# Partition-major layout of the experts' row buffers in HBM

**Trace summary.** One profiled execution on the slowest core, in us unless ns is written; L12 is line 12 of the kernel. 1 busy time (PEld: TensorE's weight loads), 2 busy tenths in 40 slices (PEclk: granted clock), 3 DMA queues, 4 the chain that ended last, 5 costly groups with the idle time before them and its releaser, 6 DMA issues.

```text
span 1503.7 us, 35523 instructions
## 1 busy us (share of the span) xinstructions
PE 1436.8 (96%) x16137; PEld 897.6 (60%) x16137; DVE 436.2 (29%) x898; ACT 305.4 (20%) x551; POOL 129.4 (9%) x185
## 2 busy tenths in 40 slices
PE   7998999999989989999999899899999899999998
PEld 6885799999978665575575443244244244234344
DVE  6775656655577532000000000000000000010021
ACT  5445544444454443000000000000000000000000
POOL 1322140000012442000000000000000000000100
PEclk9999999999999979999999999999999999999999
DMA  9638886545743356999999999899899899999995
GB/s 325 218 107 253 287 301 201 167 121 166 235 143 122 133 225 256 354 418 416 336 418 420 344 419 419 324 419 419 332 419 418 337 418 417 349 417 418 377 410 233
DMA packets 165599, 470.38 MB, mean 313 GB/s; under 512 B 9668, under 2 KB 107972, under 8 KB 136516
## 3 DMA queue, kind: packets, MB, share of 16 engines
q1 hardware_dynamic: 157796, 438.62, 76.3%
q0 software_dynamic: 7648, 29.43, 5.5%
HBM read 450.32 MB, written 17.69 MB: 311 GB/s over the span
## 4 chain that ended last, share of the span: by engine, by line
PE 80%; DMA 8%; DVE 6%; ACT 2%; issue 2%; SPq 2%; POOL 0%; DVEq 0%; ACTq 0%
PE psum L1146 33%; PE psum L1186 19%; DMA wexp<-in_w_moe 7%; PE psum L339 7%; PE psum L340 7%; PE psum L341 7%; DVE wlo L335 2%; PE psum L856 1%; PE psum L782 1%; SPq L516 1%; PE psum L917 1%; ACT whi L331 1%; PE psum L791 1%; DVE hl L1540 1%; PE psum L878 0%
## 5 line engine op out<-in xcount | busy, mean ns | idle before, releaser
L1146 PE MATMUL psum<-wexp,xg 128*32 128x512 f32 (+1 forms) x6144 | 594.7, 547 | 23.4 <-DMA wexp<-in_w_moe 23.1
L1146 PEld LDWEIGHTS psum<-wexp,xg 128*32 128x32 f32 x6144 | 231.7, 112 | 380.9 <-issue 331.3
L1186 PE MATMUL psum<-wexp,act 128*32 128x256 f32 x5376 | 292.7, 379 | 0.6 <-DMA wexp<-in_w_moe 0.6
L1931 DVE TENSOR_TENSOR am<-sg,psum 128x512 f32<-128x512 f32 (+1 forms) x48 | 26.9, 616 | 793.4 <-PE psum L1146 718.5
L1186 PEld LDWEIGHTS psum<-wexp,act 128*32 128x32 f32 x5376 | 177.2, 110 | 115.4 <-issue 2.0
L339 PE MATMUL psum<-hh,whi 128*128 128x288 f32 x696 | 213.0, 306 | 2.8 <-DVE wlo L335 2.8
L340 PE MATMUL psum<-hl,whi 128*128 128x288 f32 x696 | 206.8, 297 | 0.0
L341 PE MATMUL psum<-hh,wlo 128*128 128x288 f32 x696 | 206.5, 297 | 0.0
L335 DVE TENSOR_TENSOR wlo<-raw,whi 128x2048 fp32r<-128x2048 f32 (+1 forms) x66 | 140.4, 2127 | 70.1 <-ACT whi L331 70.0
L339 PEld LDWEIGHTS psum<-hh,whi 128*128 128x128 f32 x696 | 132.5, 190 | 9.3 <-issue 4.6
L340 PEld LDWEIGHTS psum<-hl,whi 128*128 128x128 f32 x696 | 132.4, 190 | 1.3
(11 more groups left out here) (298 smaller groups left out, 1044.6 us busy)
## 6 DMA issues: line engine op xcount, KB each, us to landing
wexp<-in_w_moe SPq DMA_DIRECT2D x224, 1024.0 KB, 20.5
wexp<-in_w_moe SPq DMA_DIRECT2D x128, 768.0 KB, 13.7
raw<-in_w_gu_dense SPq DMA_DIRECT2D x22, 1024.0 KB, 5.2
wexp<-in_w_moe SPq DMA_DIRECT2D x32, 512.0 KB, 20.9
raw<-in_w_qkv_a SPq DMA_DIRECT2D x12, 1024.0 KB, 10.3
raw<-in_w_down_dense SPq DMA_DIRECT2D x16, 704.0 KB, 4.5
raw<-in_w_q_b SPq DMA_DIRECT2D x6, 1024.0 KB, 5.0
keys_a<-in_cache_a_k SPq DMA_DIRECT2D x20, 256.0 KB, 3.5
```

The lines of the kernel that those rows point to most:

```text
L1146: ins = nc.tensor.matmul(ps[NG * part + r][32 * j:32 * j + 32, 0:wd], xg[:, r, 32 * k:32 * k + 32], wexp[:, q % RING, wd * j:wd * j + wd], ...
L1186: ins = nc.tensor.matmul(ps[6 + r // 2][32 * j:32 * j + 32, 256 * (r % 2):256 * (r % 2) + 256], act[:, r, 32 * kk:32 * kk + 32], wexp[:, q ...
L1931: V.tensor_tensor(am[:, r, 0:wd], sg[:, r, 0:wd], ps[NG + r][:, 0:wd], ALU.mult).then_inc(sem("gated_up"), 1)
```

**Timings so far.**

| | before |
|---|---|
| time, median of 3 runs | 1505.39 us (1499.28 to 1505.77) |
| profiled execution | 1505.39 us, its span 1503.7 us |
| PE busy | 1436.8 us (96%) |
| gate and up matmuls, L1146 | 594.7 us busy, 6144 of them |
| down matmuls, L1186 | 292.7 us busy, 5376 of them |
| experts' stage, first L1146 to last L1186 | 583.75 to 1492.1 us |
| HBM traffic, mean over the span | 311 GB/s |
| highest rate in 40 slices of the span | 420 GB/s |

**Reference program.**

```python
def swiglu(x, w_gu, w_down):
    g, u = jnp.split(x @ w_gu, 2, axis=-1)
    return (jax.nn.silu(g) * u) @ w_down

def moe_ffn(x, w_router, w_gu, w_down):
    logits = jnp.einsum('nd,de->ne', x, w_router, preferred_element_type=jnp.float32)
    top_val, top_idx = lax.top_k(logits, TOP_K)
    gates = jax.nn.softmax(top_val, axis=-1).astype(x.dtype)
    ...
    def run_block(args):
        toks, e = args
        return swiglu(x_pad[toks], w_gu[e], w_down[e])
    ...
    return jnp.sum(out[dest_orig].reshape(n, TOP_K, d) * gates[..., None], axis=1)
```

**Modification.**

`h_rows` and `o_rows` are laid out as SBUF is: block, partition, group, 256 values. The load and the store of a block become one transfer each, in which every partition moves 3 KB in one piece, where three transfers moved 1 KB pieces. A token row now lies in HBM as four pieces of 1 KB in different places. So each indirect transfer of whole rows becomes four of quarter rows (24 in place of 6, both for the scatter and for the gather), and VectorE computes four row numbers for each. The semaphore counts follow.

```diff
--- before.py
+++ after.py
@@ -266,24 +266,16 @@
         sel = at("sel", 93696, [P, 12, 3 * NE])
         pslot = at("pslot", 94848, [P, 3, NE])
         gslot = at("gslot", 94944, [P, 3, NE])
-        rowf = at("rowf", 92160, [P, 4, 3])
-        rowi = at("rowi", 92352, [P, 4, 3], I32)
+        rowf = at("rowf", 92160, [P, 4, 3, 4])
+        rowi = at("rowi", 92352, [P, 4, 3, 4], I32)
+        rowe = at("rowe", 92544, [P, 6])
         mst = at("mst", 95264, [P, 3, 8])
         ovf = at("ovf", 95360, [P, 12, 2 * NE])
         tabf = at("tabf", 96128, [P, 16])
         tab = at("tab", 96192, [P, 16], I32)
-        h_rows = nc.dram_tensor("h_rows", (NBLK, CAP, D), F32, kind="Internal").ap()
-        o_rows = nc.dram_tensor("o_rows", (NBLK + 1, CAP, D), F32, kind="Internal").ap()
-        h_flat, o_flat = (x.rearrange("b s d -> (b s) d") for x in (h_rows, o_rows))
-
-        def whole(rows, i):
-
-            return rows[i].rearrange("s d -> (s d)").rearrange("(p n) -> p n", p=P)
-
-        def third(rows, n, r):
-
-            return rows[bass.ds(n, 1), 32 * r:32 * r + 32, :].rearrange("b s (j d) -> (b j) s d", d=256)
-
+        h_rows = nc.dram_tensor("h_rows", (NBLK, P, NG, 256), F32, kind="Internal").ap()
+        o_rows = nc.dram_tensor("o_rows", (NBLK + 1, P, NG, 256), F32, kind="Internal").ap()
+        h_parts, o_parts = (x.rearrange("b p r d -> (b p r) d") for x in (h_rows, o_rows))
         T_E, T_H, T_N = 0, OVER + 1, 2 * OVER + 2
         pgt = sb("pgt", [1, 2 * NSEQ], I32)
         qs = sb("qs", [P, 2])
@@ -467,7 +459,7 @@
                 load_piece(eng, p, W[p])
                 if p == P_DN:
                     eng.wait_ge(sem("zeros_ready"), 1)
-                    eng.dma_start(whole(o_rows, NBLK), zeros[:, :, :].rearrange("p r d -> p (r d)")).then_inc(sem("out_stored"), 16)
+                    eng.dma_start(o_rows[NBLK], zeros[:, :, :]).then_inc(sem("out_stored"), 16)
 
             def expert_piece(e, q):
                 lo, hi = P * EXP_AT[q], P * EXP_AT[q + 1]
@@ -505,15 +497,13 @@
                     if q == RING + 2:
 
                         eng.wait_ge(sem("out_copied"), 2 * n + 2)
-                        for r in range(NG):
-                            eng.dma_start(third(o_rows, n, r), out_rows[:, r, :])\
-                                .then_inc(sem("last_stored" if last else "out_stored"), 16)
+                        eng.dma_start(o_rows[bass.ds(n, 1)].rearrange("b p r d -> p (b r) d"), out_rows[:, :, :])\
+                            .then_inc(sem("last_stored" if last else "out_stored"), 16)
                     if q == 20 and not last:
 
-                        eng.wait_ge(sem("rows_moved"), 96)
+                        eng.wait_ge(sem("rows_moved"), 384)
                         eng.wait_ge(sem("xg_ready"), n + 1)
-                        for r in range(NG):
-                            eng.dma_start(xgs[:, r, :], third(h_rows, h_next, r)).then_inc(sem("xg_loaded"), 16)
+                        eng.dma_start(xgs[:, :, :], h_rows[bass.ds(h_next, 1)].rearrange("b p r d -> p (b r) d")).then_inc(sem("xg_loaded"), 16)
 
 
             def entry(at, most):
@@ -624,9 +614,9 @@
             nc.gpsimd.memset(zeros[:, :, :], 0.0).then_inc(sem("zeros_ready"), 1)
             eng.wait_ge(sem("zeros_ready"), 1)
             for i in range(NBLK):
-                eng.dma_start(whole(h_rows, i), zeros[:, :, :].rearrange("p r d -> p (r d)")).then_inc(sem("cleared"), 16)
+                eng.dma_start(h_rows[i], zeros[:, :, :]).then_inc(sem("cleared"), 16)
             for i in range(NE, NBLK):
-                eng.dma_start(whole(o_rows, i), zeros[:, :, :].rearrange("p r d -> p (r d)")).then_inc(sem("cleared"), 16)
+                eng.dma_start(o_rows[i], zeros[:, :, :]).then_inc(sem("cleared"), 16)
             norm_add("norm_b", KD - 1)
             eng.wait_ge(sem("added_dn"), KD)
             eng.wait_ge(sem("out_stored"), 16)
@@ -686,15 +676,17 @@
             for c in range(3):
                 w = TB[c][1]
                 for i in range(2):
-                    nc.gpsimd.indirect_dma_start(h_flat, bass.IndirectOffsetOnAxis(ap=rowi[0:w, i, c:c + 1], axis=0),
-                                                 htok[0:w, c, :], None).then_inc(sem("rows_moved"), 16)
-
-            eng.wait_ge(sem("rows_moved"), 96)
-            eng.wait_ge(sem("last_stored"), 48)
+                    for j in range(4):
+                        nc.gpsimd.indirect_dma_start(h_parts, bass.IndirectOffsetOnAxis(ap=rowi[0:w, i, c, j:j + 1], axis=0),
+                                                     htok[0:w, c, 256 * j:256 * j + 256], None).then_inc(sem("rows_moved"), 16)
+
+            eng.wait_ge(sem("rows_moved"), 384)
+            eng.wait_ge(sem("last_stored"), 16)
             for i in range(2):
                 for c, (t0, w) in enumerate(TB):
-                    nc.gpsimd.indirect_dma_start(mixed[i][0:w, c, :], None, o_flat,
-                                                 bass.IndirectOffsetOnAxis(ap=rowi[0:w, 2 + i, c:c + 1], axis=0)).then_inc(sem("rows_moved"), 16)
+                    for j in range(4):
+                        nc.gpsimd.indirect_dma_start(mixed[i][0:w, c, 256 * j:256 * j + 256], None, o_parts,
+                                                     bass.IndirectOffsetOnAxis(ap=rowi[0:w, 2 + i, c, j:j + 1], axis=0)).then_inc(sem("rows_moved"), 16)
             for b in "ab":
                 eng.wait_ge(sem(f"k_stored_{b}"), 32)
                 eng.wait_ge(sem(f"v_stored_{b}"), 32)
@@ -1473,7 +1465,7 @@
 
                 nc.scalar.activation(qs[:, 0:1], eps, ACT.Silu)
                 eng.wait_ge(pieces_used, PER * n + PRE)
-                eng.wait_ge(sem("out_stored"), 48 * n + 16)
+                eng.wait_ge(sem("out_stored"), 16 * n + 16)
                 for i in range(2):
                     out_copy(i, "out_copied")
                 for r in range(NG):
@@ -1881,15 +1873,28 @@
             starts = ov(2).rearrange("p (e b) -> p e b", b=2)[:, :, 0]
             V.scalar_tensor_tensor(out=ovf[:, 3, 0:NE], in0=starts, scalar=float(CAP), in1=con("extra"), op0=ALU.mult, op1=ALU.add)
             V.tensor_tensor(s3(10), pslot[:, :, :], con("row0").rearrange("p (c e) -> p c e", e=NE), ALU.add)
+            V.tensor_scalar(s3(7), pslot[:, :, :], 2 * CAP + 0.5, None, ALU.is_gt)
             chain(V.tensor_scalar(s3(8), pslot[:, :, :], CAP + 0.5, None, ALU.is_gt))
+            chain(V.scalar_tensor_tensor(out=s3(6), in0=s3(8), scalar=-float(CAP), in1=pslot[:, :, :], op0=ALU.mult, op1=ALU.add))
+            chain(V.scalar_tensor_tensor(out=s3(6), in0=s3(7), scalar=-float(CAP), in1=s3(6), op0=ALU.mult, op1=ALU.add))
+            V.tensor_scalar(s3(11), s3(6), 64.5, None, ALU.is_gt)
             chain(V.tensor_tensor(s3(8), s3(8), ovf[:, 3, 0:NE].unsqueeze(1).to_broadcast([P, 3, NE]), ALU.mult))
             chain(V.tensor_tensor(s3(10), s3(10), s3(8), ALU.add))
+            V.scalar_tensor_tensor(out=s3(11), in0=s3(6), scalar=32.5, in1=s3(11), op0=ALU.is_gt, op1=ALU.add)
+            chain(V.scalar_tensor_tensor(out=s3(10), in0=s3(10), scalar=4.0, in1=s3(6), op0=ALU.mult, op1=ALU.subtract))
+            chain(V.scalar_tensor_tensor(out=s3(10), in0=s3(11), scalar=-95.0, in1=s3(10), op0=ALU.mult, op1=ALU.add))
             V.tensor_tensor(s3(8), s3(4), s3(10), ALU.mult)
             chain(V.tensor_tensor(s3(9), s3(5), s3(10), ALU.mult))
-            V.tensor_reduce(rowf[:, 0, :], s3(8), AXX, ALU.add)
-            chain(V.tensor_reduce(rowf[:, 1, :], s3(9), AXX, ALU.add))
-            chain(V.tensor_scalar(rowf[:, 2:4, :], rowf[:, 0:2, :], float(CAP), None, ALU.add))
-            V.tensor_copy(rowi.rearrange("p k c -> p (k c)"), rowf.rearrange("p k c -> p (k c)")).then_inc(sem("route_ready"), 1)
+            V.tensor_reduce(rowe[:, 0:3], s3(8), AXX, ALU.add)
+            chain(V.tensor_reduce(rowe[:, 3:6], s3(9), AXX, ALU.add))
+
+            quarter = iota[:, 0, 0:4].unsqueeze(1).to_broadcast([P, 6, 4])
+            to_h, to_o = (rowf[:, 2 * i:2 * i + 2].rearrange("p k c j -> p (k c) j") for i in range(2))
+            chain(V.scalar_tensor_tensor(out=to_h, in0=quarter, scalar=float(CAP), in1=rowe[:, :].unsqueeze(2).to_broadcast([P, 6, 4]),
+                                         op0=ALU.mult, op1=ALU.add))
+            chain(V.tensor_scalar(to_o, to_h, 4.0 * CAP + 1.0, None, ALU.add))
+            chain(V.tensor_scalar(to_h, to_h, 1.0, None, ALU.add))
+            V.tensor_copy(rowi.rearrange("p k c j -> p (k c j)"), rowf.rearrange("p k c j -> p (k c j)")).then_inc(sem("route_ready"), 1)
 
             chain(V.tensor_reduce(tabf[:, T_N:T_N + 1], ov(0), AXX, ALU.max))
             V.tensor_scalar(tabf[:, T_N:T_N + 1], tabf[:, T_N:T_N + 1], float(OVER), None, ALU.mult)
@@ -1936,7 +1941,7 @@
                 for half in range(2):
                     if half == 1 and last:
 
-                        eng.wait_ge(sem("rows_moved"), 192)
+                        eng.wait_ge(sem("rows_moved"), 768)
```

(2 more changed lines are left out.)

**Estimate beforehand.** TensorE and the weight stream, at nearly one pace, were taken to bound the experts. Of 38 us of streaming regained TensorE could take 31; less 5 for used-up reserve gave -26 us: 1479 us, between 1466 and 1500.

**Effect.** The kernel now needs 0.61% more time.

The change made the kernel slower: 1508.18 us (median of 20 runs, 1504.47 to 1515.47) against 1499.22 us (20 runs, 1491.26 to 1505.77). The ratio is 1.0061, with a 95% interval of 1.0046 to 1.0078, so 7 to 12 us were added where 26 us less was forecast. (The forecast was counted from the 1505.39 us of three runs; over 20 runs that kernel takes 1499.22 us.) The profiled execution after has a span of 1504.7 us.

What follows compares the result with a forecast made beforehand.

Steps and rivals of the forecast that it cites:

- What bounds the experts: Stage of eight experts, 908 us: TensorE and weight stream run at nearly one pace; about 31 us is waiting and lowered clock.
- The gain from fewer transfers: Block loads and stores on the weight queue: 38 us of streaming regained, of which TensorE can take at most 31 us.
- The price of the indirect transfers: Scatters at the first expert: 24 transfers take 31 us to start; TensorE doesn't stop, 5 us taken off.
- the reserve: Twelve buffered weight pieces hold 27 us of TensorE work; the queue's hold uses it up, priced at 5 us.
- The hold of the weight queue: First row load, issued at 608.8 us before, must wait until about 620, holding the weight queue some 11 us.
- What needs the rows: Last expert: gathers end 24 us later, about 1445; additions still precede the down projection's second half; TensorE doesn't await row numbers.
- The feared way to the slow side: Scatters hold the weight queue over 30 us, gathers the last expert's second half another 15: about 1515 us; slower 0.08.

**Why the prediction was wrong.**

**The main cause.** The measured 0.6% is the difference of two large terms. The new layout with one load and one store per block and the six indirect transfers of before (the rows then land in the wrong order, the work and the bytes are the same) made the kernel 35 us faster (1463.4 us, ratio 0.976). The added indirect transfers cost 45 us, as TensorE issues almost nothing while GpSimd starts many of them in a row: 24 took 29 us to start, and the first expert's gate and up went from 73.6 to 96.0 us, the last expert's from 74.6 to 97.1 us, together 45 us. The times of 73.6 and 74.6 us are those of the run with six indirect transfers. Eighteen extra scatters in the otherwise unchanged kernel before lengthened the first expert's gate and up by 22.5 us in the same way, and with the 24 transfers each way in groups of four, each group started only when the one before had landed, the changed kernel took 1469.6 us.

**What bounds the experts: right.** The prediction held that TensorE and the weight stream run at nearly one pace and that interruptions of the stream starve TensorE. After the change the rate is 413 GB/s and TensorE is never dry in the middle experts. Its own pace was put at 110 us per expert and is 108.4, so the stage held about 37 us of waiting and lowered clock where the prediction counted 31 (it took 871 us with merged transfers and six indirect ones, and 908 us before).

**The gain from fewer transfers: nearly the right size, its reason in part open.** The forecast was 31 us, capped by TensorE's pace; the layout and the merged transfers with six indirect transfers gave 35 us. From 840 to 990 us the matmuls rose from 1767 to 1907. The prediction spoke of two transfers and of 3 KB pieces as one thing; with the pieces left at 1 KB the time was 1463.9 us, so the larger pieces are not what made the gain. What is left is the number of transfers or their shape: each of the six walked through HBM with an outermost step over the four quarters of a row, the merged ones over 128 partitions, and for 2 us at each group only 0.23 to 0.28 of the DMA engines' time was used (945 to 947 and 961 to 963 us), which neither run with merged transfers shows. No run separates the two. In a queue that is kept full, the trace differs from a sentence of the Trainium skill, page "DMA: Bandwidth & Descriptors", section "Issuing engines are not separate DMA queues", that the sequencer's time to initiate a DMA is usually small against the DMA itself. The three row loads of one block held SyncE for 11.0 us, though their 393 KB need 0.9 us at 420 GB/s; the one merged load held it for 0.4 us. For this queue the measurement decides.

**The price of the indirect transfers: the step that failed.** The prediction put the issuing of 24 transfers by GpSimd at 31 us, and it took 29.7 us (580.2 to 609.9 us). But it priced only who waits for the rows: TensorE "doesn't stop there", it said, and took 5 us off for the reserve. It took TensorE's own rate as given. Measured, that term is 45 us. A small sign was in the trace of the kernel before, with six scatters from 585.8 us on:

```profile
586.00:590.00 4.00, 4.00 (x44) 1.22 (x40) 2.08 (x13) 2.34 (x5) 3.08 (x4) 1.00 0.58 145
590.00:594.00 4.00, 4.00 (x33) 0.91 (x25) 0.00 (x0) 0.00 (x0) 2.49 (x3) 1.00 1.01 402
594.00:598.00 4.00, 3.88 (x37) 1.50 (x40) 0.00 (x0) 0.00 (x0) 0.00 (x0) 1.00 1.03 427
```

The busy column says 4.00 and 3.88, the count says 33 and 37 in place of 44: TensorE slows for about 2 us around 594 us, 7 to 8 us after the first transfer and just as the sixth ends, which cost it about 1 us. Eighteen more transfers lie wholly in the slow phase.

**The hold of the weight queue: didn't occur.** An 11 us wait of the first row load for the scatters was forecast. TensorE was late itself, so that load came up for issue only at 624.1 us, when the scatters had ended. The queue did crawl, with six weight pieces issued in 26 us, but for buffers that TensorE had not freed.

**What needs the rows: right.** The gathers ended at about 1413 us, the additions on VectorE before 1437 us, and the down matmuls started at 1456.6 us right behind gate and up. The longer VectorE chain of row numbers had nobody waiting. The feared way to the slow side, a queue held for over 30 us and gathers that come too late, gave the right sign with the wrong mechanism.

**What stays open.** The runs show that a long unbroken series of indirect transfers slows TensorE and that pauses prevent it. They don't show by what path. Data traffic is not it: during the last four scatters (32 rows each, 606 to 610 us) the DMA engines are 0.10 busy, and TensorE is slowest just there, with two matmuls in 4 us. That agrees with the Trainium skill, page "SBUF — State Buffer", section "Who interferes with whom", that DMA traffic doesn't contend with a compute engine. Late loading of the program doesn't look like it either: the trace has a DMA queue for instructions, which in the changed kernel brings 16 KB every 12 to 13 us around the slow stretch and none between 583.5 and 619.5 us. But TensorE starts only 244 matmuls and weight loads in that time, and at full pace it starts 247 to 329 between two such transfers. So their absence can follow from the slow stretch and need not be its cause. What slows TensorE about 8 us after the first indirect transfer stays open.

**What to carry to other kernels.**

Look at the small transfers in a queue that must stay full, and not only at their bytes: six of 128 KB with an outer dimension of four cost 5 to 8 us per expert in five of the eight, two of 384 KB over all 128 partitions cost TensorE nothing, with pieces of 1 KB as with 3 KB. A layout that makes a bulk transfer simpler may multiply the indirect ones; more than about six in a row from GpSimd slowed TensorE to a quarter of its rate and then below a tenth. So keep them few, or start them in small groups with pauses (here four, then 4 to 7 us), and look at matmul counts per window, not at busy time, around such a series.

**What the runs showed of the hardware.**

- With indirect transfers started every 1.2 to 1.3 us, TensorE's rate falls about 8 us after the first one: at 592 us with the first at 583.8, at 588.7 with 580.2, at 1392 with 1383.4. (The first is the kernel with eighteen extra scatters, the others are the changed kernel.) It recovers within 2 to 3 us after the last. In between a single matmul with its weight load takes 1.4 to 2.1 us.
- The granted clock falls to 0.50 (1.2 GHz) after TensorE has issued 12, 8, 6 and 3 matmuls in 4 us (606 to 614 us). Matmuls flow again from 612 us, and the clock is 1.00 in the window from 618 us. It is not what starts the slow stretch: 8 matmuls in 4 us were already all there was at 1.00.
- Plain transfers from GpSimd didn't do this. In the kernel before it starts 18 of them without a pause, 0.54 us each, from 199.9 to 209.6 us, and TensorE keeps its rate (other matmuls, and a series of only 9.7 us):

```profile
200.00:204.00 4.00, 4.00 (x32) 4.00 (x31) 2.29 (x1) 1.49 (x2) 4.00 (x8) 1.00 0.85 313
204.00:208.00 4.00, 4.00 (x32) 4.00 (x31) 0.00 (x0) 0.00 (x0) 4.00 (x9) 1.00 0.98 287
208.00:212.00 4.00, 4.00 (x31) 3.90 (x30) 1.69 (x1) 1.78 (x2) 1.60 (x3) 1.00 1.05 420
```
